# Four high parts, then four low parts: a longer run of each kind of matmul in a weight-stationary panel

## The diff under test

In `panel` the inner loop takes four neighbouring tiles at a time in place of two: four high matmuls, then their four low matmuls. The wait for the second half and the two signals stand at the same tiles as before.

```
@@ -1806,8 +1806,8 @@
                         mine = [t for t in order if int(at + t >= half_) == h and not (h == 0 and t in late)]
                         if h:
                             mine += list(late)
-                        for n in range(0, len(mine), 2):
-                            for t in mine[n:n + 2]:
+                        for n in range(0, len(mine), 4):
+                            for t in mine[n:n + 4]:
                                 g = int(at + t >= half_)
                                 u = at + t - g * half_
                                 if g and u == 0:
```

## What the kernel has to compute

```
proj = h @ w_in
return x + jnp.concatenate([y_a, y_b, y_m], axis=-1) @ w_out
...
q, k, v, g = jnp.split(h @ w_in, [H * DK, 2 * H * DK, 2 * H * DK + H * DV], axis=-1)
```

## The kernel as it stood

| what | value |
|---|---|
| median of 3 runs | 2692.83 us (2692.82 to 2693.25) |
| span of the profiled execution | 2691.0 us, 1.8 us below the median |
| TensorE busy | 2660.7 us, 99% of the span |
| weight loads | 2293.2 us, 85% |
| VectorE busy | 1890.0 us, 70% |
| ScalarE busy | 1396.8 us, 52% |
| DMA | 187 GB/s on average |

### One profiled run, no edit

The page is one execution under the profiler, slowest core; times in us unless marked ns, Lnnn a source line. Parts: engine busy times, 40 slices in busy tenths (PEclk is TensorE's granted clock), DMA queues, the critical chain, the costliest instruction groups (busy, mean ns, idle before and its releaser), DMA issues.

```text
span 2691.0 us, 42728 instructions
## 1 busy us (share of the span) xinstructions
PE 2660.7 (99%) x14622; PEld 2293.2 (85%) x14622; DVE 1890.0 (70%) x2945; ACT 1396.8 (52%) x2090; POOL 61.4 (2%) x84
## 2 busy tenths in 40 slices
PE   8999999999999999999999999999999999999998
PEld 7888888888888888888888888888888888888887
DVE  6766778888777777776777656666777576575775
ACT  5555467765555555565555545554554344343443
POOL 0000000000000111000000000000000000000000
PEclk9999999999999999999999999999999999999999
DMA  7755565555673454666555555555556556556553
GB/s 273 207 203 187 188 211 188 185 181 178 189 246 129 153 154 141 201 194 211 177 185 177 175 189 173 180 181 172 199 178 201 194 186 195 191 188 192 194 186 131
DMA packets 120007, 502.20 MB, mean 187 GB/s; under 512 B 9168, under 2 KB 9296, under 8 KB 82160
## 3 DMA queue, kind: packets, MB, share of 16 engines
q1 hardware_dynamic: 114880, 479.23, 53.4%
q0 software_dynamic: 4032, 20.03, 2.3%
q10 hardware_dynamic: 1008, 1.78, 0.2%
HBM read 492.58 MB, written 8.43 MB: 186 GB/s over the span
## 4 chain that ended last, share of the span: by engine, by line
PE 85%; issue 7%; DVE 3%; ACT 2%; DVEq 1%; POOL 1%; DMA 0%; ACTq 0%; SPq 0%; POOLq 0%
PE pj L1819 39%; PE pj L1825 20%; PE pj L1849 7%; PE pj L1853 7%; PE pj L1852 7%; DVE w_lo L945 1%; ACT w_hi L507 1%; POOL gen L468 1%; PE pj L2277 1%; PE mx L1867 1%; PE mx L2235 1%; PE pj L2002 1%; PE pj L2280 0%; PE mx L2253 0%; DMA xT<-in_mem 0%
## 5 line engine op out<-in xcount | busy, mean ns | idle before, releaser
L945 DVE TENSOR_TENSOR w_lo<-raw,w_hi 128x1024 fp32r<-128x1024 f32 (+1 forms) x1010 | 1131.2, 1126 | 487.7 <-ACT w_hi L507 475.7
L507 ACT ACTIVATE w_hi<-raw 128x1024 fp32r<-128x1024 f32 (+1 forms) x1010 | 982.3, 978 | 719.5 <-PE pj L1819 377.7
L1819 PE MATMUL pj<-hs,w_hi 128*128 128x512 f32 x3792 | 1205.9, 399 | 0.6 <-DVE w_lo L945 0.6
L1825 PEld LDWEIGHTS pj<-hs,w_lo 128*128 128x128 f32 x3792 | 712.3, 188 | 167.8
L1825 PE MATMUL pj<-hs,w_lo 128*128 128x256 f32 x3792 | 745.8, 278 | 0.0
L1819 PEld LDWEIGHTS pj<-hs,w_hi 128*128 128x128 f32 x3792 | 581.5, 189 | 5.9 <-issue 1.9
L1819 PE MATMUL pj<-ys,w_hi 128*128 128x512 f32 x1328 | 419.1, 397 | 3.2 <-DVE ys L965 2.7
L512 ACT ACTIVATE half<-pj 128x256 f32<-128x256 f32 x371 | 140.9, 380 | 383.7 <-PE pj L1825 362.4
L1825 PEld LDWEIGHTS pj<-ys,w_lo 128*128 128x128 f32 x1328 | 250.2, 188 | 59.1
L1825 PE MATMUL pj<-ys,w_lo 128*128 128x256 f32 x1328 | 261.7, 278 | 0.0
L1849 PE MATMUL pj<-w_hi,ys 128*128 128x512 f32 x560 | 218.4, 390 | 0.0
(11 more groups left out here) (352 smaller groups left out, 2030.8 us busy)
## 6 DMA issues: line engine op xcount, KB each, us to landing
raw<-in_w_up SPq DMA_DIRECT2D x64, 1024.0 KB, 4.9
raw<-in_w_down SPq DMA_DIRECT2D x64, 1024.0 KB, 5.7
raw<-in_w_ssd SPq DMA_DIRECT2D x48, 1024.0 KB, 4.8
raw<-in_w_ret_a SPq DMA_DIRECT2D x48, 1024.0 KB, 4.8
raw<-in_w_ret_b SPq DMA_DIRECT2D x48, 1024.0 KB, 4.8
raw<-in_w_out SPq DMA_DIRECT2D x64, 640.0 KB, 4.0
raw<-in_w_gate SPq DMA_DIRECT2D x32, 1024.0 KB, 4.9
raw<-in_w_mem SPq DMA_DIRECT2D x16, 1024.0 KB, 7.4
```

The source lines that it names most:

```text
L507: A(hi, w, ACT.Copy).then_inc(hi_ready, 1)
L945: TT(lo, w, hi.bitcast(F32), ALU.subtract).then_inc(split_ready, 1)
L1819: ins = mm(pj[:, k], w_hi[:, s + g, u], moving[t], start=opens and t == 0, stop=False)
L1825: ins = mm(pj[:, k, 0:T], w_lo[:, s + g, u], moving[t][:, 0], start=False, stop=closes and t == order[-1])
```

## Expected

TensorE's stream of matmuls was taken to bound the kernel. To the 2692.8 us before, 4.2 us of spacing and 3.8 of waits were added, giving 2700.8 us, with a range from 2689 to 2715.

## On the chip

The kernel needs nearly the same time, 0.44% more.

The changed kernel takes 2704.4 us, median of six runs, against 2692.8 us before, also six, so 11.6 us slower. One of the six ran at a granted clock of 0.752 over a span of 3273.0 us; it is left out of the ratio, 1.0044 with a 95% interval of 1.0032 to 1.0056, and the median of the other five is 2704.1 us. The forecast was 2700.8 us and slower.

What follows compares the result with a forecast made beforehand.

Steps and rivals of the forecast that it cites:

- The bound: Whole kernel: TensorE, busy for 99% of the span, sets the time; others matter only where TensorE waits for them.
- Spacing: Matmul starts in the 1,280 groups of four in `panel`: 3.3 ns more a group, +4.2 us, ends -10.2 and +19.2.
- the start of both runs: A group of four whose highs and lows both cost as when a long run begins: 0.93 + 0.47 = 1.40 us.
- the floor: A group of four with highs and lows settled at once: 1.385 us, 8 ns under the 1.393 of two pairs.
- the toll: Time lost in going from low to high matmuls: some 23 ns, paid in the first four highs or so.
- Waits: Two lows moved behind each of 16 waits inside groups, 0.235 us each: +3.8 us, bounds nothing and 5.4.
- The tests named for it: Waits on VectorE in the profile after: line 2171 grows from 2.8 to some 4.7 us, line 2074 from 1.1 to 2.0.
- Order free: Rival: going from two to four tiles in `panel` moves nothing in matmul distances, only waits count; 2696.6 us, chance 0.22.
- The full toll: Rival: every group of four pays dear highs and settled lows, 1.408 us, +15 ns; 2715.8 us, chance 0.20.
- longer runs settle: Rival: four highs pay no more than two, each group takes 1.385 us, -10.2 us in all; 2686.4 us, chance 0.13.

Runs made afterwards that it cites:

- the kernel with this part alone: Groups of four only where no other work or wait stands before the third or fourth tile, other tiles in pairs; 2701.37 us against 2692.69 before, ratio 1.0032.
- an uneven order: Against the kernel before, plain halves of eight run five high, one low, two high, two low, one high, five low; 2687.12 us against 2692.49, ratio 0.9980.
- the eight kernels: Kernel before (pairs), changed kernel (fours), fours without moved work, eights, single tiles and three uneven orders; 346.7 to 353.3 ns per tile in the gate stage.

## Looking back

### Why the prediction was right, and where it was not

**The bound held.** TensorE's stream set the time, VectorE and ScalarE were busy for as long as before within 2 us, and no new wait for `w_lo` came at the halves.

**Spacing: the direction right, the size not.** The step that failed is "I take the nearest rows, the start of both runs, for three groups in four and the floor for the fourth, because in the pairs too the toll differs from one to the next". The start of both runs was the right price, 0.93 + 0.47 forecast and 0.92 + 0.48 measured, 1.400 either way. The floor for one group in four was not: in a repeating order the matmuls fall into a cycle, and whole stages have every group at 1.400 or 1.400 and 1.407 in turn. Only 100 of 994 groups were under 1.392. The term was +4.2 us, and measured +9.1 from the starts and +8.7 by the kernel with this part alone. With all groups at the price that the rows gave, it would have been 1,280 x 7 = 9.0. The floor itself was a little too low: with lows settled at 120.0 ns it is 1.387 us, 6 ns under two pairs and not 8.

**Waits: about twice too large.** For the mla scores the step was right, eight times 0.23. For ssd the saying "What queues behind these waits is the panel's own lows and then the next panel; nobody takes over" failed: three waits of the next halves for `w_lo` stood in the trace of before, 0.6 us of them in the earlier trace rows, and absorbed the delay of three sums; the wait for tile 3 of out0 absorbed that of the fourth and its own. The term was +3.8 us; measured +1.8, with -0.5 to +4.6 as the interval. The tests named for it, 4.7 us at line 2171 and 2.0 at line 2074, were badly chosen: a wait's row grows by the high matmul that the idle now includes.

**The rivals.** Order free is refuted by the kernel with the spacing alone. The Trainium skill ("TensorE: Matmul & The Clock Gate", "Back-to-back issue gap") says that in a stream of weight loads and matmuls both set the spacing; its formula for the gap of an isolated matmul at the full clock, columns / 2.4 + 2.5 ns, knows no order and gives 215.8 and 109.2 ns for 512 and 256 columns. Here settled runs are 226.7 and 120.0 ns apart, and one and the same 1,008 matmuls of the gate stage take from 174.7 to 178.1 us by their order alone. The full toll has its price in part of the groups, 1.407 of its 1.408, but not in all. That longer runs settle is refuted for four and for eight, and yet its floor was reached, at 1.387, by another road: by the order, not by the length of the runs.

The two errors, 4.5 to 4.9 us too little on spacing and 2.0 too much on waits, make 2.5 to 2.9 of the 3.6 us by which the time was missed; the rest is within the intervals. They have opposite signs, so that the sum came this close is in part luck: the spacing alone was off by more than half of what it measured.

### What to carry to other kernels

Where two shapes of matmul take turns in a saturated stream, price an order by the distance of starts over a whole stage and not by counting changes of kind: runs of four and of eight were dearer here than pairs, and an uneven order cost no more than settled runs. When the rows give a price for one group of a repeating order, take it for all groups. Before a delay is added up, look downstream for the next wait on another engine, which takes it back.

### What had not been expected of the hardware

Prices come in steps: the rates of the eight kernels lie at 0, 1, 7, 13, 20, 27, 33 and 53 ns above the best per half, all near multiples of 6.67 ns, which is 16 periods of 2.4 GHz. One order of instructions can settle in two lengths, 350.0 and 350.8 ns per tile; why one or the other is not shown. And the settled distances of the two shapes differ by 226.7 - 120.0 = 106.7 ns, which is 256 periods of 2.4 GHz for 256 more columns, so that each leaves the same 13.3 ns beside its columns.
